# A decoder layer on eight cores: four first weight blocks loaded in pieces with x, pieces issued by ScalarE, and zeros run through ScalarE and TensorE first

## What was changed

The number of blocks that come in pieces (FIRST) goes from two to four. ScalarE issues the first piece of each of the four; SyncE issues the other twelve between the chunks of x. The high parts of the first three blocks get places of their own. GpSimd first fills 128 x 256 with zeros; ScalarE then runs one Silu on a column of them (which loads its table), and TensorE multiplies them five times into a bank that nothing reads, both ahead of their waits for x. TensorE takes four blocks chunk by chunk of x instead of two.

```diff
--- before.py
+++ after.py
@@ -214,6 +214,7 @@
         Vfox = at("Vfox", [P, NT, S], F32, 122)
         branch = at("branch", [P, NB], F32, 130)
 
+        zeros = at("zeros", [P, M], F32, 76)
         xq = at("own_tokens_turned", [P, KD, OWN], F32, 132)
         oT = {k: at(f"o_{k}", [P, 4, OWN], F32, kb) for k, kb in (("mem", 134), ("mla", 135), ("fox", 153))}
         mask = at("mask", [P, S], F32, 136)
@@ -282,7 +283,7 @@
         raw_at |= {f"m{i}": 114 + 4 * i for i in range(2)} | {f"v{i}": 122 + 4 * i for i in range(2)}
         RAW = {k: at(f"raw_{k}", [P, 1024], F32, o) for k, o in raw_at.items()}
         LO = {k: at(f"wlo_{k}", [P, 1024], F32R, o) for k, o in raw_at.items()}
-        HI = [at(f"whi_{i}", [P, 1024], F32R, 4 * i) for i in range(4)]
+        HI = [at(f"whi_{i}", [P, 1024], F32R, o) for i, o in enumerate((0, 4, 8, 12, 116, 120, 124))]
 
 
 
@@ -319,7 +320,7 @@
             best = min(choice, key=lambda c: last[c])
             return best, last[best]
 
-        FIRST = 2
+        FIRST = 4
         again = {"e": E_FREE, "a": A_FREE}
         raw_place, raw_before, raw_lap = {}, {}, {}
         for n in range(BLOCKS):
@@ -328,7 +329,10 @@
             raw_lap[n] = sum(raw_place[m] == raw_place[n] for m in range(FIRST, n + 1))
         hi_place, hi_before = {}, {}
         for n in SPLIT:
-            hi_place[n], hi_before[n] = oldest(range(4 if n < B["cq"] else 2), hi_place, lambda c: 0)
+            if n < FIRST - 1:
+                hi_place[n], hi_before[n] = 4 + n, -1
+            else:
+                hi_place[n], hi_before[n] = oldest(range(4 if n < B["cq"] else 2), hi_place, lambda c: 0)
 
         ps = ctx.enter_context(nc.psum_tensor("ps", [P, 8, NB], F32))
 
@@ -342,7 +346,7 @@
         c_in, k_in, mem_in = sem("c_in"), sem("k_in"), sem("mem_in")
         ln1_in, ln2_in, ln3_in = sem("ln1_in"), sem("ln2_in"), sem("ln3_in")
         tab_in, gb_in, f_rows, y_out = sem("tab_in"), sem("gb_in"), sem("f_rows"), sem("y_out")
-        x_hi, x_lo = sem("x_hi"), sem("x_lo")
+        x_hi, x_lo, zeroed = sem("x_hi"), sem("x_lo"), sem("zeroed")
         first_in = [sem(f"first_in{i}") for i in range(4 * FIRST)]
         first_hi, first_lo = sem("first_hi"), sem("first_lo")
         silu_done, h_done, hs_hi, hs_lo = sem("silu_done"), sem("h_done"), sem("hs_hi"), sem("hs_lo")
@@ -401,7 +405,8 @@
 
         def pieces_after(k):
 
-            return {0: (0, 1), 1: (2, 3), 3: (4, 5), 5: (6, 7)}.get(k, ())
+            first = {0: 0, 1: FIRST, 3: 2 * FIRST, 5: 3 * FIRST}
+            return range(first[k], first[k] + FIRST) if k in first else ()
 
         def piece_columns(i):
             return slice(i // FIRST * 256, (i // FIRST + 1) * 256)
@@ -454,9 +459,9 @@
             xk = xT.rearrange("(k p) n -> k p n", p=P)
             for k in range(KD):
                 sp.dma_start(xstage[:, k, :], xk[k]).then_inc(x_in[k], 16)
-                for i in pieces_after(k):
+                for i in pieces_after(k) if k else ():
                     sp.dma_start(piece_of(RAW, i), weights[i % FIRST, :, piece_columns(i)]).then_inc(first_in[i], 16)
-            for n in range(2, 9):
+            for n in range(FIRST, 9):
                 load(n)
             sp.dma_start(cst[:], consts).then_inc(c_in, 16)
             sp.dma_start(mask[:], mask_in).then_inc(k_in, 16)
@@ -484,6 +489,7 @@
 
         @blk.gpsimd
         def _(pool):
+            nc.gpsimd.memset(zeros[:], 0.0).then_inc(zeroed, 1)
             for n in SPLIT[FIRST:]:
                 if low_by_pool[n]:
                     pool.wait_ge(w_hi, highs[n])
@@ -558,13 +564,17 @@
                 copy(hhi[:, f % RING, :], h[:, f, :]).then_inc(hs_hi, 1)
 
 
+            for i in range(FIRST):
+                act.dma_start(piece_of(RAW, i), weights[i % FIRST, :, piece_columns(i)]).then_inc(first_in[i], 16)
+            act.wait_ge(zeroed, 1)
+            nc.scalar.activation(unused, zeros[:, 0:1], ACT.Silu)
             for k in range(KD):
                 act.wait_ge(x_in[k], 16)
                 copy(xhi[:, k, :], xstage[:, k, :]).then_inc(x_hi, 1)
                 for i in pieces_after(k):
                     act.wait_ge(first_in[i], 16)
                     copy(HI[hi_place[i % FIRST]][:, piece_columns(i)], piece_of(RAW, i)).then_inc(first_hi, 1)
-            highs_through(3)
+            highs_through(FIRST + 1)
             for f in range(NF):
                 na = B["up1"] + 2 * f
                 if f == NF - 1:
@@ -1101,6 +1111,9 @@
                     ins.then_inc(w_used, 1)
 
 
+            pe.wait_ge(zeroed, 1)
+            for _ in range(5):
+                mm(ps[:, 7, 0:M], zeros[:, 0:P], zeros[:], start=True, stop=True)
             for k in range(KD):
                 pe.wait_ge(x_lo, k + 1)
                 for n in range(FIRST):
@@ -1109,7 +1122,7 @@
                     ins = feature_part(n, k, n, (xhi, xlo))
                     if k == KD - 1:
                         ins.then_inc(w_used, 1)
-            for f in range(1, NF):
+            for f in range(FIRST // 2, NF):
                 if f >= 2:
                     pe.wait_ge(h_done, f - 1)
                 for ab in range(2):
```

## The program it belongs to

```python
def swiglu_ffn(x, w_in, w_down):          # x (512, 1024), w_in (1024, 5632), w_down (2816, 1024)
    a, b = jnp.split(x @ w_in, 2, axis=-1)
    return (jax.nn.silu(a) * b) @ w_down

x = layer_norm(ALPHA * x + 0.5 * swiglu_ffn(x, ffn1_w_in, ffn1_w_down), ln1_g, ln1_b)
x = layer_norm(ALPHA * x + hybrid_mixer(x, ...), ln2_g, ln2_b)
x = layer_norm(ALPHA * x + 0.5 * swiglu_ffn(x, ffn2_w_in, ffn2_w_down), ln3_g, ln3_b)
```

## Where the time went without the edit

| | |
|---|---|
| time, median of 3 runs | 638.26 us (638.08 to 660.88) |
| profiled execution, span of the slowest core (3) | 640.1 us |
| spans of the eight cores in it | 627.8 to 640.1 us |
| TensorE matmul busy | 615.5 us (96%) |
| VectorE, ScalarE, GpSimd busy | 151.2, 182.3, 184.4 us |
| moved by DMA | 120.28 MB, mean 188 GB/s |

### Its profile

One profiled execution on the slowest core, in us unless ns is written; L12 is line 12 of the kernel. 1 busy time (PEld: TensorE's weight loads), 2 busy tenths in 40 slices (PEclk: granted clock), 3 DMA queues, 4 the chain that ended last, 5 costly groups with the idle time before them and its releaser, 6 DMA issues.

```text
span 640.1 us, 8059 instructions; the slowest of 8 cores (627.8 to 640.1 us)
## 1 busy us (share of the span) xinstructions
PE 615.5 (96%) x2923; PEld 442.8 (69%) x2923; DVE 151.2 (24%) x218; ACT 182.3 (28%) x265; POOL 184.4 (29%) x95
## 2 busy tenths in 40 slices
PE   4899999999999999999999989999999999799995
PEld 3788888888888888888888779665557774333331
DVE  3100000320000003112111584136643333200001
ACT  4522222223222224224222152336443332010010
POOL 0643444444444444344444186000200000100000
PEclk9999999999999999999999999999999999978887
DMA  7993222323323222952220045998899988999990
GB/s 221 305 325 117 97 93 97 98 99 99 99 99 99 99 98 76 276 207 94 91 78 1 2 134 155 307 340 272 231 322 349 335 277 258 310 336 329 335 326 28
DMA packets 37205, 120.28 MB, mean 188 GB/s; under 512 B 4912, under 2 KB 7104, under 8 KB 37168
## 3 DMA queue, kind: packets, MB, share of 16 engines
q1 hardware_dynamic: 36144, 117.25, 56.7%
q0 software_dynamic: 944, 2.40, 1.8%
q10 hardware_dynamic: 80, 0.13, 0.1%
HBM read 118.96 MB, written 0.26 MB: 186 GB/s over the span
## 4 chain that ended last, share of the span: by engine, by line
PE 91%; DVE 2%; DMA 2%; SPq 1%; issue 1%; ACT 1%; POOL 1%; DVEq 0%; ACTq 0%; POOLq 0%
PE ps L1070 43%; PE ps L1122 17%; PE ps L1088 17%; PE ps L1270 3%; PE ps L1172 2%; DMA raw_s<-weights 2%; PE ps L1098 2%; PE ps L1298 1%; PE ps L1247 1%; PE ps L1255 1%; PE ps L1308 1%; POOL wlo_s L490 1%; PE ps L1339 1%; SPq L456 1%; SPq L458 1%
## 5 line engine op out<-in xcount | busy, mean ns | idle before, releaser
L1070 PE MATMUL ps<-xhi,whi 128*128 128x512 f32 x352 | 138.2, 393 | 10.2 <-DVE wlo_s L792 6.9
L1070 PE MATMUL ps<-xlo,whi 128*128 128x512 f32 x352 | 137.7, 391 | 0.0
L490 POOL TENSOR_TENSOR wlo_s<-raw_s,whi 128x1024 fp32r<-128x1024 f32 x28 | 67.7, 2428 | 98.3 <-ACT whi L529 98.3
L1070 PEld LDWEIGHTS ps<-xhi,whi 128*128 128x128 f32 x352 | 66.6, 189 | 25.3 <-issue 11.4
L490 POOL TENSOR_TENSOR wlo_e<-raw_e,whi 128x1024 fp32r<-128x1024 f32 x24 | 57.4, 2393 | 72.8 <-ACT whi L529 72.8
L1070 PEld LDWEIGHTS ps<-xlo,whi 128*128 128x128 f32 x352 | 66.7, 189 | 13.6
L839 DVE SCALAR_TENSOR_TENSOR h<-silu,ps 128x512 f32<-128x512 f32 x22 | 15.1, 687 | 204.0 <-PE ps L1070 200.5
L490 POOL TENSOR_TENSOR wlo_r<-raw_r,whi 128x1024 fp32r<-128x1024 f32 x20 | 49.0, 2454 | 48.9 <-ACT whi L529 48.9
L1070 PE MATMUL ps<-xhi,wlo_s 128*128 128x512 f32 x144 | 56.7, 394 | 0.0
L1122 PE MATMUL ps<-whi,hhi 128*128 128x512 f32 x176 | 54.5, 391 | 0.3 <-POOL wlo_s L490 0.3
L1122 PE MATMUL ps<-whi,hlo 128*128 128x512 f32 x176 | 54.2, 389 | 0.0
(11 more groups left out here) (288 smaller groups left out, 831.7 us busy)
## 6 DMA issues: line engine op xcount, KB each, us to landing
raw_s<-weights SPq DMA_DIRECT2D x62, 512.0 KB, 11.0
raw_r<-weights SPq DMA_DIRECT2D x40, 512.0 KB, 7.7
raw_e<-weights SPq DMA_DIRECT2D x38, 512.0 KB, 10.9
raw_a<-weights SPq DMA_DIRECT2D x23, 512.0 KB, 17.8
raw_q<-weights SPq DMA_DIRECT2D x11, 512.0 KB, 14.8
raw_x<-weights SPq DMA_DIRECT2D x8, 512.0 KB, 7.9
raw_x<-weights SPq DMA_DIRECT2D x8, 384.0 KB, 15.7
raw_m<-weights SPq DMA_DIRECT2D x5, 512.0 KB, 15.5
```

The source lines that it names most:

```text
L490: nc.gpsimd.tensor_tensor(parts_of(n)[1][:], RAW[raw_place[n]][:], parts_of(n)[0][:].bitcast(F32), ALU.subtract).then_inc(w_lo_pool, 1)
L1070: ins = mm(ps[:, bank, 0:width], weights_of(w, P)[:, k, :], xp[:, k, :], start=k == 0 and i == 0, stop=k == KD - 1 and i == 2)
```

## On the chip

Run time stayed within half a per cent, down by 0.43%.

| | before | after |
|---|---|---|
| time, median | 638.26 us | 636.19 us |
| ratio after/before, 95% interval | | 0.9957 (0.9941 to 0.9973) |
| profiled execution, slowest core | 640.1 us | 633.5 us (core 3) |
| spans of the eight cores | 627.8 to 640.1 us | 626.6 to 633.5 us |

The change made the kernel faster by 2.1 us by the medians and by 2.7 us by the ratio (1.7 to 3.8 us by its interval). Some executions of either kernel take 2% to 14% longer, at a lower granted clock on some cores, and every ratio here leaves them out. The profiled executions lie 6.6 us apart, which is more than the times do: in the last 80 us the profiled execution of before had a lower granted clock than that of after (on the pages, the last five of 40 slices read 78887, in tenths of full speed, and after 89998), which no run here ties to the change.

A forecast was written before the change was run, and what follows sets the result against it. TensorE was taken to bound the first 35 us, with 12.9 us of overhead. First matmul 0.6, zeros 2.2 and GpSimd wait 1.8, less 1.3 of added waits, gave 3.3 us: 634.9 us, between 631.8 and 637.8.

The forecast's parts named there:

- The overhead of the start reaches the end nearly whole: First 35 us, TensorE sets the end: what the start gives back, of 12.9 us overhead, should reach the end nearly whole.
- The wait for GpSimd's low part of the third block goes: TensorE within the first four weight blocks: its wait for GpSimd's low part disappears, 1.8 us won.
- The first matmul comes 0.6 us earlier, at 6.3 us: TensorE's start: table load moves ahead, but the first step needs 768 KB instead of 512 KB; 6.3 against 6.92 us.
- Delay and slow clock named together as the way to a slower kernel: Start: pieces in two queues delay each other and x, TensorE drops to the slow clock; 641 us, no separate chance given.
- The zeros take the slow pitch: TensorE's start: zeros absorb the matmuls at 0.43 us pitch instead of 0.227, 2.2 us won.
- From the second step on the transfers keep up: Steps of two x chunks: 5.5 us of TensorE work against about 3.3 us of transfer at 300 GB/s.
- The waits in the first steps grow from 1.5 to 2.8 us: First step: pieces three and four, then the second set, come late; TensorE's wait grows to about 2.8 us, 1.3 us lost.
- The sum: Terms for the first four blocks: 0.6 + 2.2 + 1.8 - 1.3 = 3.3 us won, to about 635 us.
- The table load of 1.28 us off the path: ScalarE's start: the load between x's arrival and its first copy moves ahead; counted within the first matmul's move to 6.3 us.

## Review

### Why the prediction was right, and where it missed

The prediction was 634.9 us, between 631.8 and 637.8, for a gain of 3.3 us; 636.19 us came, a gain of 2.1 us by the medians and 2.7 us by the ratio (0.9957, 0.9941 to 0.9973). Timed again later, the same kernel gained 1.0 us (0.9984). The number lies in the range, but the arrival of x was misjudged. "The mark" below is the start of TensorE's 97th real matmul, the first behind the first four weight blocks.

**The main cause.** The gain is what four blocks in step with x give, less what ScalarE's issuing of the first pieces costs by bringing x late. Running four weight blocks in step with x, instead of two, leaves TensorE with enough work in each step; with all pieces issued by SyncE this was worth about 3 us: on one chip the kernel with four blocks, and without zeros on TensorE, took 0.9957 of the kernel before, and the one with two blocks and zeros 1.0008; their marks were at a median of 31.0 and 33.8 us over the eight cores. The zeros do not explain this, as taking them out changed no kernel's time measurably. Against it stands ScalarE's issuing: giving only the issuing back to SyncE took the changed kernel from 635.61 to 633.48 us on one chip, so about 2 us of the gain were lost by it. What is left, 1 to 2.7 us, is not tied to any one part: in the changed kernel, two blocks put back for four left the time at 635.49 us, and the zeros taken off TensorE at 635.13 us, against 635.61 us. The likely reason is that x is late there, and what TensorE waits for then hides what the parts would give; no run shows this by itself.

**The overhead of the start reaches the end nearly whole: right as far as it can be seen.** From the mark to the start of the down projection, every core of every run took 217.6 to 217.7 us. The median mark moved from 33.7 to 31.5 us, 2.2 us, and the time by 2.1 us; in the second comparison the mark was at 31.9 us, 1.9 us earlier, and the time 1.0 us shorter. The marks are from one execution of each kernel, and from the mark to the end the cores of the profile after differ by 6.6 us among themselves.

**The wait for GpSimd's low part of the third block goes, 1.8 us: right for core 3.** Core 3, the slowest, waited 1.8 us there before; after, TensorE goes from the fourth to the fifth block without a gap. Putting two blocks back brought 2.1 us of that wait back on core 3. But on the other cores the wait had been smaller (none to 1.7 us), so over the cores less was won.

**The first matmul comes 0.6 us earlier, at 6.3 us: wrong, and this is the step that failed.** It came at 6.7 to 8.7 us over the cores, with a median of 7.3 us, against 6.9 to 7.9 us and 7.5 us. The prediction took the table load out of the way and allowed 0.7 us for the larger first step. But x itself came later: it was there at 3.7 to 4.4 us before, and with ScalarE's pieces in flight beside it ScalarE could first copy it at 4.8 to 7.6 us; with the same pieces behind it in SyncE's queue, at 3.7 to 4.5 us. The Trainium skill says in "DMA: Bandwidth & Descriptors", section "Issuing engines are not separate DMA queues", that transfers started by ScalarE and SyncE run on the same 16 DMA engines and interleave, and that issuing from several engines saves only the time to initiate them. The trace agrees as far as it goes: both queues moved packets in the first 8 us (on one core 0.24 MB and 0.55 MB), and x came 3.9 us later than with one queue. The saving it speaks of was there: SyncE issued x's second chunk at about 1.5 us, right behind the first, and at 3.39 us with all pieces in its own queue. No gain from it is seen, since by 3.9 us it also put four pieces of the second step beside what the first step needs.

**Delay and slow clock named together as the way to a slower kernel: partly borne out.** The prediction gave that case 641 us. Its mechanism was real, but on some cores only: on core 1 of the changed kernel x came at 6.78 us, TensorE paused 2.56 us after the zeros, and from 10 to 12 us its granted clock was 0.50, which is the 1.2 GHz level. That core reached its mark at 34.5 us, later than the median of 33.7 us before, and one more did (34.2 us). Five others reached it at 30.8 to 31.8 us, and the time fell.

**The zeros take the slow pitch, 2.2 us won: mis-sized.** Taking TensorE's zeros out cost nothing measurable with ScalarE issuing (635.13 against 635.61 us; the mark from 31.9 to 32.2 us at the median), and with SyncE issuing at most about 1 us (0.9957 against 0.9948, overlapping intervals, on two chips; 31.0 against 29.8 us, where late first pieces on four cores are mixed in). The traces show two reasons. With ScalarE issuing, the zeros often did not keep the pitch: on five of eight cores 6 to 14 real matmuls were slow all the same. With SyncE issuing and four blocks they did (none to three slow matmuls, against 7 to 14 without zeros), but in the first step TensorE waits for pieces, and without zeros the slow matmuls stand where the warm core stood idle. The 2.2 us were counted as if the matmuls were back to back.

**From the second step on the transfers keep up: right.** In neither profile of the changed kernel does TensorE wait for a chunk of x, on any core. On core 3 it has no wait of note from 9 us until its mark at 31.06 us; the prediction's own sum for this point was 34.7 - 3.3 = 31.4 us. The 1024 KB of a step take 3.5 us at 300 GB/s and not 3.3, still well below the 5.5 us of work.

**The waits in the first steps grow from 1.5 to 2.8 us: wrong way on core 3, too high elsewhere.** Core 3 of the changed kernel had about 0.3 us of them, and core 0, at the full pitch throughout, 1.9 us (0.76 and 1.11 us), since the late start of x gave the pieces time to land.

**The sum: near on core 3 by misses that cancel.** All its terms were read from core 3. From start to start of its matmuls, that core lost 0.4 us at the first matmul where 0.6 us were to be won, and won 0.7 us of slow pitch instead of 2.2, 1.9 us at the third block, where 1.8 were forecast, and 1.4 us of waits for x where 1.3 us were to be lost. That adds up to 3.7 us against the forecast 3.3. The median mark moved only 2.2 us: the other cores had less to win at the third block and in waits for x, and three of them got x only after 6.6 us.

**The table load of 1.28 us off the path: seen, not priced alone.** It lies at 3.01 to 4.29 us after the change, ahead of x. With SyncE issuing, ScalarE has no issues of its own ahead of it and it lies at 1.45 to 2.73 us. No run kept the load behind x with all else changed, so its share stays open.

Three things are open. Why the first chunk is delayed by so different amounts, from nearly nothing to 3 us, on different cores was not settled: on one core both kernels moved as many bytes in 8 us, so it was order; on another the changed kernel moved 0.79 against 1.33 MB, so it was rate as well. Whether a second queue does this, or only that more is asked for early (1.5 MB against 1.0 MB by 3.9 us), no run tells. And the two comparisons of the same changed kernel disagree on the size of the gain, 0.9957 and 0.9984, with no run to explain it, so two ratios of different comparisons that lie as near as these are not told apart.

### What to carry to other kernels

Starting an engine earlier pays only if it then has enough work for each transfer that it waits for; widen the step first, then move the start. Issuing the first weight pieces from a second engine brought x later here, not earlier: put the bytes that the first step needs alone in front, and see when the first chunk lands on every core, since the slowest core's page showed the good case here. Work that warms an engine is worth only as much as the slow stretch would have delayed what follows, less what it would have waited anyway, and only if the engine is still warm when the work comes. And take a sum's terms from all cores, not only from the slowest: core 3's waits before were larger than those of the others.

### What was not expected of the hardware

- The first chunk of x, 256 KB, issued at 1.07 us in every kernel, was ready for ScalarE at 3.7 to 4.5 us with one issuing engine and at 4.5 to 7.6 us with two, on cores that changed from one execution to the next.
- TensorE kept its full pitch over a pause of 0.64 us after the zeros (core 0 of the changed kernel, starts 0.23 to 0.31 us apart). On core 1, after a pause of 2.56 us, three matmuls still came at that pitch, and after 0.95 us more of waiting the next ones were 0.42 to 0.57 us apart, at a granted clock of 0.50 from 10 to 16 us. The core had been warm for a few matmuls: it is a fall, and not a late start. Core 3 was slow at once after a pause of 1.19 us, so the length of the pause alone does not tell.
- The granted clock of the first microseconds does not show the slow pitch: in the kernel before it reads 1.00 from 5 to 10 us, where matmuls start 0.43 us apart, and on core 3 of the changed kernel 1.00 from 7 to 10 us. There only the distance between starts tells.
- The table load of 1.28 us was followed by the first activation without a pause: the load at 1.45 us, the activation at 2.75 us. "ScalarE: Activation LUTs" of the Trainium skill, section "What ACT_TABLE_LOAD costs", gives about 1283 ns for the load, which agrees, and about 1380 ns of drain besides for every switch to a different set. That drain did not show here, neither at a load that was the engine's first instruction nor later, between other work, as on core 3 of the kernel before:

```profile
252.61 1.06 ACT L529 ACTIVATE whi<-raw_e 128x1024 fp32r<-128x1024 f32 x1 [3.84 <-PE ps L1070]
253.69 1.28 ACT L550 ACT_TABLE_LOAD   x1
254.99 0.20 ACT L550 ACTIVATE moments<-cst 128x1 f32<-128x1 f32 x1
```
